# One core of a decoder trunk: in the seven-product groups DVE forms the next group's two weight sums behind, not ahead of, the third and fourth sums of products

**Profiler page.** How to read it: one execution, slowest core, us unless ns; L and a number is a source line. 1 busy time by engine, 2 the same in 40 slices (tenths; PEclk the granted TensorE clock), 3 DMA queues, 4 the chain that set the end, 5 groups by cost and what they waited for, 6 DMA issues and landing times.

```text
span 3018.3 us, 53505 instructions
## 1 busy us (share of the span) xinstructions
PE 2910.3 (96%) x21220; PEld 2680.0 (89%) x21220; DVE 1639.8 (54%) x3129; ACT 914.7 (30%) x1789; POOL 1739.0 (58%) x1193
## 2 busy tenths in 40 slices
PE   6999999999999999999989999999999999999997
PEld 4789989999977799999976588999997999899997
DVE  3253674636563774636565547463663536856363
ACT  2220142414220342414233314241432302424141
POOL 2446547758656456858620045685764465478685
PEclk8999999999999999999999999999999999999999
DMA  6633434343344534444321334444422333222332
GB/s 232 243 111 91 125 109 160 94 124 100 98 126 126 183 113 161 147 139 148 96 66 47 94 122 136 148 141 140 140 78 79 97 94 102 65 84 85 85 98 74
DMA packets 450485, 354.84 MB, mean 118 GB/s; under 512 B 26120, under 2 KB 424832, under 8 KB 437933
## 3 DMA queue, kind: packets, MB, share of 16 engines
q1 hardware_dynamic: 435744, 324.79, 34.8%
q10 hardware_dynamic: 14493, 26.63, 3.0%
HBM read 337.86 MB, written 5.25 MB: 114 GB/s over the span
## 4 chain that ended last, share of the span: by engine, by line
PE 46%; issue 23%; POOL 18%; POOLq 8%; DVE 3%; DVEq 1%; ACT 1%; SPq 1%; DMA 0%; ACTq 0%
PE pb L1162 45%; POOL w_lo L1001 15%; POOLq L1000 7%; POOL prod L1027 1%; POOL diag L1010 1%; DVEq L3017 0%; POOL t_raw L1091 0%; POOLq L1095 0%; POOLq L1093 0%; PE pb L1999 0%; DVE pr L3080 0%; POOLq L1053 0%; POOL w_lo L1043 0%; SPq L953 0%; POOL w_hi L998 0%
## 5 line engine op out<-in xcount | busy, mean ns | idle before, releaser
L998 POOL TENSOR_SCALAR w_hi<-w_raw 128x1024 fp32r<-128x1024 f32 (+2 forms) x272 | 298.1, 1096 | 753.9 <-DMA w_raw<-in_gmlp_w_in 281.0
L1001 POOL TENSOR_TENSOR w_lo<-w_raw,w_hi 128x1024 fp32r<-128x1024 f32 (+2 forms) x272 | 647.7, 2381 | 44.7 <-issue 44.7
L1162 PE MATMUL pb<-a_hi,w_hi 128*128 128x288 f32 x2176 | 594.3, 297 | 2.1 <-DVEq L3349 1.9
L1162 PE MATMUL pb<-a_lo,w_hi 128*128 128x288 f32 x2176 | 589.2, 295 | 0.0
L1162 PE MATMUL pb<-h_hi,w_hi 128*128 128x288 f32 x2144 | 562.7, 298 | 16.2 <-DVE pb L2988 5.6
L1162 PE MATMUL pb<-h_lo,w_hi 128*128 128x288 f32 x2144 | 543.6, 295 | 0.0
L1043 POOL TENSOR_TENSOR w_lo<-w_raw,w_hi 128x512 fp32r<-128x512 f32 x288 | 377.6, 1334 | 154.5 <-DVE s_raw L3024 69.0
L1162 PEld LDWEIGHTS pb<-h_hi,w_hi 128*128 128x128 f32 x2144 | 391.8, 188 | 31.1 <-DVEq L2814 8.0
L1162 PEld LDWEIGHTS pb<-a_hi,w_hi 128*128 128x128 f32 x2176 | 408.7, 188 | 9.0 <-POOL a_lo L1068 4.2
L1162 PEld LDWEIGHTS pb<-a_lo,w_hi 128*128 128x128 f32 x2176 | 409.1, 188 | 0.7
L1162 PEld LDWEIGHTS pb<-h_lo,w_hi 128*128 128x128 f32 x2144 | 388.0, 188 | 0.0
(11 more groups left out here) (377 smaller groups left out, 4906.3 us busy)
## 6 DMA issues: line engine op xcount, KB each, us to landing
ada_w<-in_ada_w SPq DMA_DIRECT2D x80, 1024.0 KB, 7.3
w_raw<-in_ffn_w_gate SPq DMA_DIRECT2D x88, 512.0 KB, 3.8
w_raw<-in_ffn_w_up SPq DMA_DIRECT2D x88, 512.0 KB, 3.8
w_raw<-in_gmlp_w_in SPq DMA_DIRECT2D x64, 512.0 KB, 4.1
w_raw<-in_ffn_w_down SPq DMA_DIRECT2D x64, 512.0 KB, 4.3
w_raw<-in_gmlp_w_out SPq DMA_DIRECT2D x32, 512.0 KB, 4.8
w_raw<-in_ffn_w_down SPq DMA_DIRECT2D x32, 384.0 KB, 3.8
w_raw<-in_conv_w_pw SPq DMA_DIRECT2D x24, 512.0 KB, 4.0
```

Of the source, the lines that this page charges most:

```text
L998: nc.gpsimd.tensor_scalar(w_hi[:, s, 0:w], w_raw[:, s, 0:w], 1.0, 1.0, ALU.mult, ALU.mult).then_inc(split_hi, 1)
L1001: nc.gpsimd.tensor_tensor(w_lo[:, s, 0:w], w_raw[:, s, 0:w], w_hi[:, s, 0:w].bitcast(F32), ALU.subtract).then_inc(split_lo, 1)
L1162: return nc.tensor.matmul(out, lhsT, rhs, start=start, stop=stop)
```

**Timings so far.**

- time, median of 3 runs: 3022.29 us (3021.33 to 3022.39)
- the profiled execution: 3020.06 us, span 3018.3 us
- PE busy: 2910.3 us, 96%
- PE weight load busy: 2680.0 us, 89%
- DVE busy: 1639.8 us, 54%
- POOL busy: 1739.0 us, 58%
- ACT busy: 914.7 us, 30%
- granted TensorE clock, mean: 0.991

**Task.**

```python
D_MODEL, SEQ, DEC_BATCH, DEC_SEQ, DEPTH = 1024, 512, 8, 8, 4
FFN_DIM = ((8 * D_MODEL + 3 * 256 - 1) // (3 * 256)) * 256      # 2816

def swiglu_ffn(h, wg, wu, wd):
    return (jax.nn.silu(h @ wg) * (h @ wu)) @ wd
...
        fp = swiglu_ffn(xp * (1 + sc2p) + sh2p, ffn_w_gate[i], ffn_w_up[i], ffn_w_down[i])
        fs = swiglu_ffn(xs * (1 + sc2s) + sh2s, ffn_w_gate[i], ffn_w_up[i], ffn_w_down[i])
```

**Patch.** In each group that has a next group in its stage (60 of 72) DVE runs the two sums of the next group's weights (`form_sums`) after the two sums of products that end in `c22`, where they stood between `u4` and `u23` before. The release of the two banks of p5 and p7 (`acc_free`) comes with `c22`. Nothing is added or left out, and no wait is changed.

```diff
                 dve.drain()
                 dve.wait_ge(acc_ready, G.n + 3)
                 v.tensor_tensor(u4, p5, u23, ALU.add)
-                if m != ms[-1]:
-                    form_sums(l, m + 1, q + 1)
                 dve.drain()
                 dve.wait_ge(acc_ready, G.n + 4)
                 v.tensor_tensor(u23, p7, u23, ALU.add)
                 dve.drain()
                 v.tensor_tensor(c22, p5, u23, ALU.add).then_inc(acc_free, 2)
+                if m != ms[-1]:
+                    form_sums(l, m + 1, q + 1)
                 dve.wait_ge(acc_ready, G.n + 5)
                 v.tensor_tensor(c11, p2, sg[:, 0, :], ALU.add).then_inc(acc_free, 1)
                 if m != ms[-1]:
                     form_low(l, q + 1, 1)
```

**Predicted.** It took PE to bound the stages, with a DVE and POOL loop close beneath. Losses of 9 us in layer 3 and 12 us in layers 0 to 2, 21 us, less a few of 7.1 us, gave 3039 us, range 3021 to 3050.

**After the run.** Run time went up by 1.1%.

| | before | after |
|---|---|---|
| time, median | 3021.45 us (5 runs beside the changed kernel's) | 3052.19 us (3049.96 to 3054.26, 5 runs) |
| span of the profiled execution | 3018.3 us | 3048.2 us |
| DVE busy | 1639.8 us | 1665.3 us |
| granted TensorE clock, mean | 0.991 | 0.991 |

The ratio is 1.0107 (95% interval 1.0095 to 1.0118): the changed kernel is slower by about 31 us. In it L3065 and L3067 are the third and fourth sums of products, which were L3067 and L3069 before; all other lines keep their numbers. The granted clock is the same in both, so it plays no part.

The account below looks back on a forecast made before the run.

Parts of the forecast that it names:

- PE is the bound, with 0.2 us to spare per group: Stages where the change acts: PE needs 11.15 us per group, the loop of DVE and POOL 10.93 us.
- The sums come 1.08 us later and POOL's own chain gives a loop of 11.4 us: Ahead of the first weight sum: two DVE steps add 1.08 us, POOL's idle 0.61 us absorbs part, 0.47 us stays.
- L3080 is held 0.7 us longer and the loop becomes 11.93 us: DVE's L3080 waits until POOL's second low part is nearly through; L3024 comes 1.0 us later, loop 0.8 us over PE.
- Most of the 7.1 us of PE's waits for the banks of p5 and p7 comes back as a wait for the next L3059: First group of each layer: banks free about 1.6 us sooner, but L3059 isn't sooner, so only a few us are kept.
- Stages of eight in layer 3 lose 9 us: Each stage loses six times 0.8 us less about 0.5 us of slack, 4.3 us; 9 us in layer 3.
- Six stages in layers 0 to 2 lose 2 us each, 12 us: Next layer's conditioning products between some groups give slack back, leaving about 2 us lost per stage, 12 us in six.
- The strongest way to the other side: L3080 not held longer, loop near 11.4 us mostly absorbed, 7.1 us kept: 3016 us; any faster outcome had chance 0.1.

**Why the prediction was wrong in size and right in its main mechanism.**

The kernel became slower by 1.07% (3052.19 us against 3021.45). The prediction was slower by 17 us, 3039 us with a range up to 3050, so it fell 13 us short, and 2 us of that lie outside the range.

**The main cause.** DVE's product of c22 with the silu (L3080) has both inputs in SBUF. It ended 0.30 to 0.32 us behind the POOL instruction inside which it had started, so it is paid with the rest of that instruction. In the kernel before it started 1.02 us into one of POOL's low parts of 1.30 us, which read SBUF too, and took 0.59 us. In the changed kernel it starts 0.32 us into one (2808.57 against 2808.25) and takes 1.28 us. DVE's third weight form and POOL's last steps hang on it, and they release DVE's first step of the next group (L3059). The loop of the two engines went from 10.93 to 11.90 us, and so from under PE's 11.15 us per group to over it. With that one operand taken from PSUM (with other data in it) and nothing else changed, the step took 0.46 us at the same place, the loop 11.13 us, and the kernel 3012.52 us, 0.9976 (0.9967 to 0.9986) of the kernel before. The same edit in the kernel before left it at 0.9993 (0.9983 to 1.0003). By the Trainium skill ("SBUF — State Buffer", section "Who interferes with whom") a DVE instruction with two SBUF inputs contends with a GpSimd instruction that reads SBUF, and one with at most one SBUF input, outside the modes that use two ports, does not. The trace agrees: 0.33 us into a low part the step took 0.46 us with one input in PSUM, where 0.32 us into one it had taken 1.28 us with both in SBUF.

**PE is the bound, with 0.2 us to spare per group: right.** The displaced sums turned PE's 3.3 us of waits for DVE's first step (L3059) into 29.5 us in 57 places.

**The sums come 1.08 us later and POOL's own chain gives a loop of 11.4 us: the delay is right, the loop too long.** The first sum (L3015) started 1.99 us behind L3059 instead of 0.92. POOL still sat idle for 0.62 us until DVE's third form was there, so its chain did not end last. Without the hold of L3080 it did, and the loop was 11.13 us. The 11.4 us had counted POOL's low parts as in the kernel before, where the hold of L3080 had made one of them 1.51 us long instead of 1.3. It had also counted L3015 at 0.78 us, where it now took 0.69, as it no longer starts inside a POOL instruction.

**L3080 is held 0.7 us longer and the loop becomes 11.93 us: right.** It was 1.28 instead of 0.59 us, and 11.90 us. This step was read from where L3080 fell in the row of low parts, and it carries the outcome.

**Most of the 7.1 us of PE's waits for the banks of p5 and p7 comes back as a wait for the next L3059: right.** Matmul by matmul, PE gained 7.9 us in the first groups of the layers and lost 6.2 us again right behind them; in layer 1 the second group's wait for L3059 was 1.16 us. Without the hold it lost only 2.6 us again. As the trace of the kernel before shows, the waits of 7.1 us had themselves come from such a meeting: in the first group of each layer the first sum (L3015, both inputs in SBUF too) was held by a long POOL instruction, to 2.77 us instead of 0.69 in layer 1, and DVE's release of the banks stood behind it in the old order.

```profile
1139.31 2.68 POOL L1043 TENSOR_TENSOR t_lo<-t_raw,t_hi 128x1152 fp32r<-128x1152 f32 x1
...
1139.76 2.77 DVE L3015 TENSOR_TENSOR pb<-w_raw 128x512 f32<-128x512 f32 x1
```

**Stages of eight in layer 3 lose 9 us: right, 9.6 us of PE's time.** The sum took six intervals of a stage as longer and the first as unchanged. The first grew too, from 11.9 to 12.5 us.

**Six stages in layers 0 to 2 lose 2 us each, 12 us: wrong, and this is the step that failed.** PE lost 23.1 us in them, 3.9 us each. The sum counted on the next layer's conditioning products, which keep PE busy between some groups, to let DVE and POOL get ahead and so to give back 2.3 of 4.3 us per stage. They gave back about 1 us (4.8 us lost per stage in layer 3 without them, 3.9 with them). Behind such a batch in layer 1 PE lost nothing in one group, 0.5 us in the next and the full 0.8 us from the third on. The trace shows where the lead goes. Behind a batch DVE's first step is early against PE, but the sums no longer start right behind it. They now stand behind DVE's third sum (L3065), which waits for the fourth product (p7). This is the changed kernel's DVE in layer 1, right behind a batch:

```profile
1258.96 0.46 DVE L3059 TENSOR_TENSOR pr<-pb,sg 128x288 f32<-128x288 f32 x1 [3.66 <-POOL a_lo L1068]
1259.63 0.46 DVE L3062 TENSOR_TENSOR sg<-pb,pr 128x288 f32<-128x288 f32 x1 [0.22 <-PE pb L1162]
1261.27 0.46 DVE L3065 TENSOR_TENSOR pr<-pb,pr 128x288 f32<-128x288 f32 x1 [1.17 <-PE pb L1162]
...
1262.17 0.69 DVE L3015 TENSOR_TENSOR pb<-w_raw 128x512 f32<-128x512 f32 x1
```

Here 1.17 us of the lead are spent in that wait, and the sums start 3.2 us behind L3059, where the kernel before started them 1.05 us behind it in the same group (1252.43 and 1253.48). Over the kernel the third sum of products waited 12.4 us for PE in 15 places, also in the first group of each stage of eight, which is part of why the first interval grew. That wait costs nothing by itself: moved ahead of the sums alone, it left the kernel at 0.9995 (0.9986 to 1.0005). It takes away part of the slack that would have paid for a loop that is too long. That last reading comes from the trace; no run had the long loop without the wait.

**The strongest way to the other side (L3080 not held longer, loop 11.4 us, 3016 us): right that this would turn the outcome.** It was made to happen with the PSUM operand. The loop was 11.13 us, and the time 0.9976 of the kernel before.

**What to carry to other kernels.**

When two engines form a loop that runs just beneath the bound, the price of moving a step is not its displacement but where the steps behind it then fall. The same 1.08 us of displacement made this loop 0.2 us longer without the hold and 0.97 us longer with it. Lay the timelines of both engines on each other and see which DVE steps with two SBUF inputs will fall inside a POOL instruction that reads SBUF, and how much of that instruction will be left. The move can also take such a step out of one, as it did with L3015. Reading one input from PSUM took the hold away, and with it a loss of 1.1% became a gain of 0.2%; here the bank held other data, so this measures the hold and is not yet a usable fix. Slack that a stage seems to have (a batch of other work on the bounding engine) only counts if the moved work can still run ahead into it. Ask which wait stands in front of it in the new order, and count the first interval of every stage apart.

**What the runs showed of the hardware that was not expected.**

The hold follows one rule through all these traces. Wherever L3080 had both inputs in SBUF and started with more than 0.16 us of a POOL instruction left, it ended 0.30 to 0.32 us behind that instruction. That is so in 284 steps of the kernel before, the changed kernel, the one with the sums one step later and the one with the wait moved alone, without an exception, and whether the rest was 0.2 us or 2.2 us. The first sum (L3015), 512 columns wide and 0.69 us long alone, ended 0.55 to 0.57 us behind it in each of its 92 such starts. The third weight form (L3024), with one input in PSUM, took 0.69 us whether it started inside a POOL instruction or not.

Since L3080 takes 0.46 us alone, the held step began about 0.15 us before the reported end of POOL's instruction. POOL's next one, which reads the same memory, then took 1.50 in place of 1.29 us, so such a meeting costs both engines.

L3080 took 1.12 us with the sums displaced by one step of 0.54 us and 1.28 us with two. In the kernel before it took between 0.46 and 1.6 us in most groups (median 0.595 us).
